# Scan chunks of a Mamba layer with y made channels-first and two heads side by side on TensorE

### What is the reference?

```python
a_cs = jnp.cumsum(dt * A, axis=2)
xdt = x * dt[..., None]
seg = a_cs[:, :, :, None] - a_cs[:, :, None, :]
decay = jnp.exp(jnp.where(causal, seg, -jnp.inf))
cb = jnp.einsum('bclgn,bcsgn->bclsg', Cm, Bm)
y_diag = jnp.einsum('bclsge,bcsgep->bclgep', cb[..., None] * decay, xdt)
to_end = jnp.exp(a_cs[:, :, -1:] - a_cs)
chunk_states = jnp.einsum('bcsgn,bcsgep->bcgepn', Bm, xdt * to_end[..., None])
chunk_decay = jnp.exp(a_cs[:, :, -1])
...
y_off = jnp.einsum('bclgn,bcgepn->bclgep', Cm, s_in) * jnp.exp(a_cs)[..., None]
y = (y_diag + y_off).reshape((b, L) + x.shape[3:])
...
y = y + d_skip.astype(f32).reshape(G, E)[..., None] * xs
```

### What does the change do?

The operands of the diagonal product change places: x·dt of a head (64 columns) becomes the weights, and the decayed C·B moves, so y comes out with channels on partitions. Even heads use the lower, odd heads the upper 64 output partitions. The state part is added in the same PSUM bank by eight more matmuls, S of a head as weights and a copy of C scaled by that head's decay moving. ScalarE makes the exponential for that copy, GpSimd multiplies it by C. The transposes of y, the two VectorE passes that built y_nat, and acs_e go; y has two PSUM banks that alternate. The first decays of a group, from the second group on made at the end of the group before, are now made in the group itself, and one SiLU is moved one chunk later.

```diff
+        c_dec1 = a("c_dec1", [P, E, P])
+        c_dec = [Area(zb_at + (XT - 1) * 4 * T)("c_dec0", [P, E, P]), c_dec1]
...
                     pool.wait_ge(st_part, 2 * n)
                     pool.tensor_tensor(st[:, q], st[:, q], bx[:, :, :], ALU.add).then_inc(st_new, 1)

-                split(6)
+                def decayed_c(c):
+                    m = TT * g + c
+                    q = c_dec[c % 2]
+                    pool.wait_ge(c_exped, m + 1)
+                    pool.tensor_tensor(q[:, :, :], q[:, :, :], bc[:, 1, c * P:(c + 1) * P].unsqueeze(1).to_broadcast([P, E, P]), ALU.mult)\
+                        .then_inc(c_decayed, 1)
+
+                split(5)
+                decayed_c(0)
+                decayed_c(1)
+                split()
                 sample(0)
                 split()
                 sample(1)
+                decayed_c(2)
                 sample(2)
+                decayed_c(3)
                 split()
                 for b in range(3, 6):
                     sample(b)
+                    decayed_c(b + 1)
                 if not last:
                     split()
                 sample(6)
+                decayed_c(7)
                 sample(7)
                 split(4 if last else 5)

...
             ins.then_inc(acs_rowed, 1)

             def ssm_group(g, last):
+                def y_bank(c):
+                    return acc[1][:, 1024 * (c % 2):1024 * (c % 2) + 512]
+
                 def chunk_in(c):
                     m = TT * g + c
                     cs = slice(c * P, (c + 1) * P)
-                    if c == 1:
+                    if c:
                         pe.wait_ge(xde_ready, m)
-                    elif c:
-                        pe.wait_ge(y_back, m - 1)
                     for i in range(XT):
                         ins = pe.transpose(M0[:, i * P:(i + 1) * P], xb[:, i, cs], ident)
                     ins.then_inc(x_turned, 1)
...
                     pe.matmul(M1[:, 0:P], bc[:, 0, cs], bc[:, 1, cs], start=True, stop=True)
                     pe.transpose(M1[:, P:2 * P], bc[:, 0, cs], ident).then_inc(cb_done, 1)

-                def chunk_off(c):
-                    if c:
-                        pe.wait_ge(ynat_ready, TT * g + c)
+                def chunk_state(c):
+                    m = TT * g + c
+                    pe.wait_ge(xde_ready, m + 1)
+                    pe.wait_ge(bnat_ready, m + 1)
                     pe.wait_ge(s_ready, 9 * g + c + 1)
-                    pe.matmul(acc[1][:, 1024:1536], bc[:, 1, c * P:(c + 1) * P], S[:, :], start=True, stop=True).then_inc(yoff_done, 1)
+                    pe.matmul(acc[1][:, 512:1024], b_nat[:, c % 2, :], xde[:, c % 2, :], start=True, stop=True).then_inc(s_done, 1)

                 def chunk_diag(c):
                     m = TT * g + c
                     pe.wait_ge(mm_ready, m + 1)
                     pe.wait_ge(xdt_ready, m + 1)
+                    if c >= 2:
+                        pe.wait_ge(y_back, m - 1)
                     for e in range(E):
-                        ins = pe.matmul(acc[1][:, e * 64:(e + 1) * 64], dec[m % 3][:, e, :], xdt[:, c % 2, e * 64:(e + 1) * 64],
-                                        start=True, stop=True)
+                        half = slice(64 * (e % 2), 64 * (e % 2) + 64)
+                        ins = pe.matmul(y_bank(c)[half, e // 2 * P:(e // 2 + 1) * P], xdt[:, c % 2, e * 64:(e + 1) * 64],
+                                        dec[m % 3][:, e, :], start=e < 2, stop=False)
                     ins.then_inc(ydiag_done, 1)
-                    pe.wait_ge(xde_ready, m + 1)
-                    pe.wait_ge(bnat_ready, m + 1)
-                    pe.matmul(acc[1][:, 512:1024], b_nat[:, c % 2, :], xde[:, c % 2, :], start=True, stop=True).then_inc(s_done, 1)
-
-                def chunk_out(c):
+
+                def chunk_off(c):
                     m = TT * g + c
-                    pe.wait_ge(ynat_ready, m + 1)
-                    if c < TT - 1:
-                        pe.wait_ge(xde_ready, m + 2)
-                    else:
-                        pe.wait_ge(y_back, m)
-                    for i in range(XT):
-                        ins = pe.transpose(M0[:, i * P:(i + 1) * P], y_nat[:, i * P:(i + 1) * P], ident)
-                    ins.then_inc(y_turned, 1)
+                    pe.wait_ge(s_ready, 9 * g + c + 1)
+                    pe.wait_ge(c_decayed, m + 1)
+                    for e in range(E):
+                        half = slice(64 * (e % 2), 64 * (e % 2) + 64)
+                        ins = pe.matmul(y_bank(c)[half, e // 2 * P:(e // 2 + 1) * P], S[:, e * 64:(e + 1) * 64],
+                                        c_dec[c % 2][:, e, :], start=False, stop=e >= E - 2)
+                    ins.then_inc(yoff_done, 1)

                 if g:
                     project(1)
...
                     project_part(0, unit[0], unit[1], range(k, k + n))

                 for c in range(TT):
-                    chunk_off(c)
                     if c < TT - 1:
                         chunk_in(c + 1)
                     if k == KT:
...
                         k = 0
                     f0, f1, f2 = fills[c]
                     fill(f0, k, unit)
+                    chunk_state(c)
                     chunk_diag(c)
                     fill(f1, k + f0, unit)
-                    chunk_out(c)
+                    chunk_off(c)
                     fill(f2, k + f0 + f1, unit)
                     k += f0 + f1 + f2

                 pe.wait_ge(s_ready, 9 * g + 9)
-                pe.wait_ge(y_back, 8 * g + 8)
+                pe.wait_ge(xde_ready, 8 * g + 8)
                 for i in range(XT):
                     ins = pe.transpose(M0[:, i * P:(i + 1) * P], S[:, i * P:(i + 1) * P], ident)
                 ins.then_inc(s_turned, 1)
-                pe.wait_ge(ynat_ready, 8 * g + 8)
+                pe.wait_ge(y_back, 8 * g + 8)
                 if not last:
                     project(1)
                 else:
...
             def decays(g, c):
                 m = TT * g + c
                 act.wait_ge(d_loaded[m % 3], 16 * (m // 3 + 1))
+                if c >= 2:
+                    act.wait_ge(yoff_done, m - 1)
+                act.activation(c_dec[c % 2][:, :, :], dec[m % 3][:, :, :], ACT.Exp).then_inc(c_exped, 1)
+                act.wait_ge(c_exped, m + 1)
                 for e in range(E):
                     h = E * g + e
                     ins = act.activation(dec[m % 3][:, e, :], dec[m % 3][:, e, :], ACT.Relu, scale=-1.0, bias=acs_p[:, c, h:h + 1])
...
                 copy(acs_r[:, i * 512:(i + 1) * 512], MS[i][0:32, :], acs_r_ready)
             act.wait_ge(acs_r_ready, 2)
             act.dma_start(acs_rows.rearrange("c h p -> h c p"), acs_r[:, :].rearrange("h (c p) -> h c p", c=TT)).then_inc(acs_stored, 16)
-            act.wait_ge(acs_rowed, 3)
-            act.activation(acs_e[:, :, :], M1[:, 0:256].rearrange("p (c h) -> p c h", c=TT), ACT.Exp).then_inc(dt_step, 1)
             act.wait_ge(acs_rowed, 4)
             act.activation(dab[:, :, :], M0[:, P:2 * P].rearrange("p (a b) -> p a b", b=NB), ACT.Exp).then_inc(dt_step, 1)
             act.activation(cdec[:, :, :], M0[:, 256:512].rearrange("p (c h) -> p c h", c=TT), ACT.Exp).then_inc(dt_step, 1)
...
                 act.wait_ge(bc_copied, g + 1)
                 act.dma_start(bc_rows[g].rearrange("j b n -> b j n"), bcr[:, :, :]).then_inc(bc_stored, 16)
                 for i, a in ((1, 0), (2, 1), (3, 0)):
-                    if not g:
-                        decays(0, i - 1)
-                    conv_tile(a, xb[:, i, :], XT * g + i, 6 * g + 3 + i)
+                    conv_in(a, 6 * g + 3 + i, xb[:, i, :], XT * g + i)
+                    if i == 2:
+                        act.wait_ge(s_stored, 16 * g + 1)
+                    if i < 3:
+                        decays(g, i - 1)
+                    conv_finish(xb[:, i, :], XT * g + i, 6 * g + 3 + i)
                 sample_finish(xb, 2 * g + 2)
                 b_natural(0)
                 z_in(0, 1, ACT.Silu)
                 for c in range(TT):
-                    if 2 <= c < TT - 1:
-                        decays(g, c + 1)
                     if c < TT - 1:
                         b_natural(c + 1)
+                    if 1 <= c < TT - 1:
+                        decays(g, c + 1)
                     if 1 <= c < TT - 2:
                         act.wait_ge(ydiag_done, TT * g + c)
                         decay_load(g, c + 2)
...
                         z_in(1, 0, ACT.Copy)
                     if c == 5:
                         z_in(2, 0, ACT.Copy)
+                    if c == TT - 2:
                         for i in (1, 2):
                             if i == 2:
                                 act.wait_ge(moved[0], t.taken[0] + 1)
...
                     decay_load(g + 1, c)
                 conv_tile(0, bc[:, 1, :], 21 + g, 6 * g + 8)
                 sample_finish(bc, 2 * g + 3)
```

(42 more changed lines are left out.)

### What did one profiled run look like?

The page is one execution under the profiler, slowest core; times in us unless marked ns, Lnnn a source line. Parts: engine busy times, 40 slices in busy tenths (PEclk is TensorE's granted clock), DMA queues, the critical chain, the costliest instruction groups (busy, mean ns, idle before and its releaser), DMA issues. The chain is left out here.

```text
span 2342.4 us, 35150 instructions
## 1 busy us (share of the span) xinstructions
PE 2238.9 (96%) x14625; PEld 2150.5 (92%) x14625; DVE 1279.7 (55%) x2021; ACT 701.7 (30%) x1220; POOL 847.5 (36%) x437
## 2 busy tenths in 40 slices
PE   7999999999999999999988999999999999999997
PEld 7989999999999999998888889989988998899987
DVE  4654445323233338445764873776387367774456
ACT  4522101000000014223536443245234324342235
POOL 0014444333444334322113543453453444343321
PEclk9999999999999999999988999999999999999999
DMA  8641111111111113433212421332242224143432
GB/s 239 208 134 44 43 49 45 46 46 45 45 45 45 52 40 118 127 125 127 73 30 77 131 77 46 95 95 77 59 113 74 67 67 123 43 133 115 132 127 91
DMA packets 256711, 202.98 MB, mean 87 GB/s; under 512 B 7483, under 2 KB 239627, under 8 KB 255541
## 3 DMA queue, kind: packets, MB, share of 16 engines
q1 hardware_dynamic: 206302, 128.81, 18.9%
q10 hardware_dynamic: 50279, 72.35, 9.4%
HBM read 180.68 MB, written 21.14 MB: 86 GB/s over the span
## 5 line engine op out<-in xcount | busy, mean ns | idle before, releaser
L666 POOL TENSOR_TENSOR w_hi<-w_raw,zero 128x1024 fp32r<-128x1024 f32 x147 | 289.2, 1967 | 1157.6 <-PE acc L803 813.3
L803 PE MATMUL acc<-h_hi,w_hi 128*128 128x344 f32 x2472 | 552.7, 332 | 10.7 <-DVE q_lo L2344 4.3
L803 PE MATMUL acc<-h_lo,w_hi 128*128 128x344 f32 x2472 | 526.5, 321 | 0.0
L803 PE MATMUL acc<-h_hi,w_lo 128*128 128x344 f32 x2472 | 524.4, 321 | 0.0
L803 PEld LDWEIGHTS acc<-h_hi,w_hi 128*128 128x128 f32 x2472 | 413.8, 189 | 33.5 <-issue 24.5
L803 PEld LDWEIGHTS acc<-h_lo,w_hi 128*128 128x128 f32 x2472 | 419.4, 190 | 0.0
L803 PEld LDWEIGHTS acc<-h_hi,w_lo 128*128 128x128 f32 x2472 | 414.9, 189 | 0.0
L669 POOL TENSOR_TENSOR w_lo<-w_raw,w_hi 128x1024 fp32r<-128x1024 f32 x147 | 391.2, 2661 | 11.6
L2197 DVE TENSOR_TENSOR x<-acc,x 128x1032 f32<-128x1032 f32 x144 | 177.1, 1232 | 280.0 <-PE acc L832 217.5
L2499 DVE SCALAR_TENSOR_TENSOR xb<-raw,prm,xb 128x1024 f32<-128x1024 f32 x48 | 91.3, 1903 | 112.6 <-ACT xb L1873 111.4
L1900 ACT ACTIVATE dec<-dec,acs_p 128x128 f32<-128x128 f32 x256 | 78.1, 388 | 52.9 <-DMA dec<-acs_rows 52.5
(11 more groups left out here) (386 smaller groups left out, 3961.0 us busy)
## 6 DMA issues: line engine op xcount, KB each, us to landing
w_raw<-in_w_in_even SPq DMA_DIRECT2D x48, 512.0 KB, 3.9
w_raw<-in_w_in_odd SPq DMA_DIRECT2D x41, 512.0 KB, 3.9
cache<-in_cache_mem_k ACTq DMA_DIRECT2D x16, 1024.0 KB, 7.7
cache<-in_cache_mem_v ACTq DMA_DIRECT2D x16, 1024.0 KB, 5.2
dec<-acs_rows ACTq DMA_DIRECT2D x32, 512.0 KB, 4.9
w_raw<-in_w_xa_k SPq DMA_DIRECT2D x16, 512.0 KB, 5.3
w_raw<-in_w_xa_v SPq DMA_DIRECT2D x16, 512.0 KB, 4.1
w_raw<-in_w_out_even SPq DMA_DIRECT2D x16, 512.0 KB, 3.7
```

Source lines behind the costliest of these rows:

```text
L666: pool.tensor_tensor(hi, raw_ap, zcol.to_broadcast([P, width]), ALU.add).then_inc(w_hi_done, 1)
L803: ins = pe.matmul(acc[a][:, n * 512:n * 512 + CH], wt[:, s, w], mv[:, k, n * CH:(n + 1) * CH], start=(k == 0 and j == 0), stop=(k == KT - ...
```

### How long did it take before?

| | before |
|---|---|
| timed runs, median | 2347.81 us |
| span of the profiled execution | 2342.4 us |
| TensorE matmul, busy | 2238.9 us (96%) |
| VectorE, busy | 1279.7 us (55%) |
| ScalarE, busy | 701.7 us (30%) |
| GpSimd, busy | 847.5 us (36%) |
| GpSimd, mean of one weight split: high part, low part | 1967 ns, 2661 ns |

### What was predicted before the run?

TensorE was taken to set the time, with GpSimd's strict queue limiting the gain: a chunk of about 8.97 us falls to about 7.9 rather than 6.8, 35 us over 32 chunks, giving 2313 us, range 2290 to 2338.

### Did it help?

New time over old: 1.0025, so close to no change.

The changed kernel takes 2353.88 us against 2348.34 us for the kernel before in the same runs: ratio 1.0025, 95% interval [1.0017, 1.0032]. It is a little slower, where 2313 us was forecast. The span of the profiled execution is 2351.4 us.

A forecast was written before the change was run, and what follows sets the result against it.

The forecast's parts named there:

- GpSimd's added pass: GpSimd in each scan chunk: scaling C for eight heads, 1,024 elements, estimated from a 512-element row at 2.1 to 2.6 us.
- the waits in front of TensorE: Scan, before the old state product and transposes of y: 16.9 us of waits over 32 chunks, said to go.
- TensorE's gain: TensorE in the scan: 131.6 us removed, new products 62 us, so up to 70 us back, about 2.2 per chunk.
- Heads side by side: New products in the scan: two heads overlap in column strips, 60 ns per record as in sample attention, 62 us.
- The way to a slower kernel that the prediction named: New products: strips do not overlap, 154 ns per record, 158 us against 131.6, time about 2374 us; chance of slower 0.08.
- 7.5 us of GpSimd per chunk in strict order: GpSimd in the scan: three sample passes, scaling of C and four weight splits per group, some 60 us per group.

### Why was the prediction wrong?

The prediction had the time fall from 2347.81 to 2313 us. The kernel became 0.25% slower, 2353.88 us against 2348.34 in the same runs. Two steps failed. GpSimd's added pass was priced as GpSimd's own time alone, and the waits in front of TensorE were taken off with none put in their place; and TensorE's gain was sized from busy times: 0.65 us of a chunk came of it, where up to 2.2 were reckoned, waits included, and 1.1 forecast.

**The main cause.** GpSimd's new pass, the scaling of C for eight heads (2637 ns in each of 32 chunks), holds up VectorE's pass that multiplies the state S by its decay. That pass reads two operands from SBUF. Started 0.08 us after the scaling, it took 2.86 us in place of 0.68; its mean rose from 974 ns to 1273. The sum of S stands behind it, and TensorE needs that sum read out of PSUM before the next state product: it waited 21.9 us for S, up to 2.5 at a time. With the S passes rewritten so that they read one tensor from SBUF and one from PSUM, and GpSimd's work left as it was, the kernel took 2338.38 us; with the scaling cut to 16 of 1,024 elements it took 2338.14. Either way some 16 to 17 us come back (0.69% and 0.74% of the time), and the change is a gain of 0.4 to 0.5%: some 10 us, not the 35 that were forecast. The rest of the miss lies in the size of TensorE's gain and in the waits that are left.

The Trainium skill, in "SBUF — State Buffer", section "Who interferes with whom", states that a VectorE instruction with two SBUF inputs contends with a GpSimd instruction that reads SBUF, while one with at most one SBUF input (outside the 2-port modes) does not contend; its section "Summary: rules for kernel authors" adds that the second one to issue is fully blocked until the first finishes. This case's traces agree: 2.86 us against 0.68 for the pass with two, and eight passes with one tensor in SBUF and one in PSUM begun in the middle of a 2.40 us scaling and through in 1.62 us.

**Heads side by side: right.** The step from a sample-attention product in column strips at 60 ns per record to the new products held: 1,024 records cost 72.8 us where 62 were forecast, and sixteen, one product of the eight heads of a chunk, take 1.09 us, 68 ns each. The way to a slower kernel that the prediction named, strips that do not overlap and 2374 us, did not happen. The Trainium skill, in "TensorEngine Tiling (Array Packing)", section "Key Properties", states that different tiles of the array can load weights and multiply in parallel; the same numbers agree.

**TensorE's gain: oversized.** The prediction added the busy times of the old groups, 60.6, 34.4 and 19.7 us, to 114.7, less 62 for the new ones, and took the 53 us between them as TensorE's. By the same sums the groups did fall by 41.9 us. But a matmul's record overlaps with its neighbours' records (the eight diagonal products of the kernel before are busy for 1.89 us, and the next matmul starts 1.73 us after them), so busy times of neighbouring groups don't add up to elapsed time. In chunks where nothing waits, the distance between first diagonal matmuls fell from 8.97 to 8.32 us: 0.65 us per chunk, 21 us over 32 at the most, where 1.1 us per chunk was forecast. That number could be had only after the change, but the start-to-start times of the old groups could be read in the timeline before it.

**The waits: they were said to go, and grew.** The prediction removed 16.9 us of waits and put nothing in their place. TensorE's idle time in the scan (the chunks of all four groups) rose from 19.7 to 36.6 us. Of the 16.9 us only the 11.7 for y went: the other 5.2, for a pass of ScalarE, moved from the old state product to the transposes of x, which now come first. The new waits are for S. The new order itself leaves S less time: the decay of S waits for the state part of y, which TensorE made at the head of a chunk and now makes near its end, so VectorE stands 51.1 us in front of that decay where it stood 1.1 before, and the next chunk's state product needs the sum soon after. With the passes on S no longer held up, 10.1 us of waits for S are left and TensorE is idle for 25.9 us of the scan. What the new order costs by itself was not tested.

**GpSimd: the right engine, the wrong way.** The prediction reckoned 7.5 us of GpSimd per chunk in strict order and a chunk held to 7.9 us by that queue; its own terms add up to a little more, 7.6 to 8.5 us. GpSimd is busy 6.7 us per chunk (215.4 us in 32 chunks of scan), and TensorE's list of waits has none for the scaled C. What GpSimd's longer work did was to take time from VectorE, in passes that had been in the kernel all along. The rows of before could have told it: two S passes of 512 elements, 974 ns with both operands in SBUF and 682 with one in PSUM.

**The clock.** Behind some of the long waits TensorE ran at the lower of its two levels, 1.2 GHz: after a 2.50 us wait the granted clock was 0.54 over 3.70 us, and the diagonal products of a chunk took 1.92 us in place of 1.09. Three of the four waits of some 2.5 us were followed by such a fall; the fourth, 2.50 us too, was followed by a clock of 1.00, so the length of the wait doesn't settle it, and what does stays open. The mean clocks of the four scan stretches were 1.00, 0.98, 1.00, 0.98 before and 0.98, 0.98, 0.96, 1.00 after, which is some 3 us more lost (each stretch times what its clock lacks). The balance of the scan closes with it: TensorE's busy time fell by 11.7 us, which by estimate would have been about 15 at the same clock, the idle time rose by 16.9, and the scan grew by 5.2 us.

**ScalarE: no main cause.** With the added exponential cut short in six of eight chunks, the kernel took 2349.73 us, ratio to before 1.0004 [0.9989, 1.0018] against 1.0025 [1.0017, 1.0032] with it in full; TensorE still waited 20.1 us for S. A share of a few us is neither shown nor excluded.

What stays open: the sample's reductions (VectorE's passes for the eight samples), which read two SBUF operands as well, still stand behind GpSimd (476 ns on the mean, 312 before), and they do so with the scaling cut as well (485 ns). With them put in front of the S decay the kernel took 2370.25 us, since S then came after them. How much of the rest of the 21 us they cost was not measured by itself.

### What carries over to other kernels?

When work goes to GpSimd, list VectorE's passes whose tensors all lie in SBUF and that may run at the same time: price each of them as if it could wait for one whole GpSimd pass, and look at what is queued behind it. A pass whose mean differs from that of an equal pass with a PSUM operand is a sign that the two engines already meet. Where such a pass stands in a chain that TensorE waits for, let it read one operand from PSUM, here by fusing it with the sum that follows, rather than move it; and take TensorE's gain from start-to-start times in the timeline, not from sums of busy times.

### What did the runs show of the hardware that was not expected?

- One pass on VectorE took four times its time behind GpSimd, 2.86 us for 0.68 us of work, and a reduction of 0.28 us took 2.46 us, almost nine times, ending just behind GpSimd's weight split.
- Eight VectorE passes over 64 columns with a tensor in PSUM take 1.62 us together, little more than the 1.37 us of the two passes over 512 columns that they replaced (0.69 and 0.68 us), and are not held up by a GpSimd pass that runs at the same time: the longest of 256 took 283 ns.
- A wait of 2.50 us on TensorE was followed by 3.70 us at a mean granted clock of 0.54, which cost an estimated 1.7 us more; another wait of 2.50 us in the same execution was followed by a clock of 1.00.
